# Semaphores cleared inside the next stage, output stores waited for a stage later, and norms by row tile with VectorE scaling

### Which function is being tuned?

```python
def rmsnorm(x, g):
    y = x * lax.rsqrt(jnp.mean(x * x, -1, keepdims=True) + 1e-6)
    return y * g

f  = rmsnorm(x, g_mix) @ w_in             # one projection, 7504 columns
x += concat[rwkv(f), sparse_attn(f)] @ w_out   # 16 + 16 heads of 64
x += cross_attend(rmsnorm(x, g_cross), mk, mv) # 4 heads of 128, 256 memory tokens
x += hier_moe(rmsnorm(x, g_ffn))          # one of 4 groups, then 2 of 8 experts
y  = rmsnorm(x, g_final)
```

### What does the change do?

`clear` goes. A stage's semaphores are kept in a list, and the SP of the next stage sets them back with `retire(sp)`, at the end of its own list or just ahead of its last waits; `project`, `experts` and `finish` have no such call, so the semaphores of `route`, `experts` and `finish` are not set back. The two stores named above are waited for in the next stage: `s_mkv` by DVE in `rwkv_core` before it writes to the place they are read from, `so_out` (now `s_so`) by POOL in `rwkv_finish`. There, the constants `heads` move from t6 to t4. `norm_to_features` goes tile by tile: square and root follow each other on ACT, and DVE scales, the next tile between its second and third read of a PSUM bank. `finish` takes each root behind its square, and the half sums are added when DVE comes to the third tile.

```diff
+    def retire(self, eng):
+        for z in self.past:
+            eng.sem_clear(z)
+        self.past = []
+
+    def next_stage(self):
+        (self.kept.push if self.past else lambda z: z.close())(self.past_stack.pop_all())
+        self.past, self.past_stack = self.live, self.stack
         self.live, self.stack = [], ExitStack()
...
 def norm_to_features(...)
+    eps = stats[:, 1, 0:1]
     def act(a):
         for t, m in enumerate(sizes):
             wait_x(a, t)
-            if t:
-                a.wait_ge(ssq, t)
             a.activation(junk[:m, :], x[:m, t, :], ACT.Square, accum_out=stats[:m, 0, t:t + 1]).then_inc(ssq, 1)
-        for t, m in enumerate(sizes):
-            a.wait_ge(msq, t + 1)
-            a.activation(stats[:m, 2, t:t + 1], stats[:m, 1, t:t + 1], ACT.Sqrt).then_inc(rtd, 1)
-        for t, m in enumerate(sizes):
-            a.wait_ge(rst, t + 1)
-            if by_row:
-                a.activation(out[:m, t, :].rearrange("m (k p) -> m k p", p=P), x[:m, t, :].rearrange("m (p k) -> m k p", p=P),
-                             ACT.Copy, scale=stats[:m, 3, t:t + 1]).then_inc(hrm, 1)
-            else:
-                a.activation(out[:m, t, :], x[:m, t, :], ACT.Copy, scale=stats[:m, 3, t:t + 1]).then_inc(hrm, 1)
+            a.wait_ge(ssq, t + 1)
+            a.wait_ge(eps_set, 1)
+            a.activation(stats[:m, 2, t:t + 1], stats[:m, 0, t:t + 1], ACT.Sqrt, scale=1.0 / D, bias=eps[:m, :]).then_inc(rtd, 1)
     def dve(v):
+        v.memset(eps, EPS).then_inc(eps_set, 1)
+        def scale(t):
+            m = sizes[t]
             v.wait_ge(rtd, t + 1)
             v.reciprocal(stats[:m, 3, t:t + 1], stats[:m, 2, t:t + 1]).then_inc(rst, 1)
+            v.wait_ge(rst, t + 1)
+            src, dst = x[:m, t, :], out[:m, t, :]
+            if by_row:
+                src, dst = src.rearrange("m (p k) -> m k p", p=P), dst.rearrange("m (k p) -> m k p", p=P)
+            v.tensor_scalar(dst, src, stats[:m, 3, t:t + 1], None, ALU.mult).then_inc(hrm, 1)
+        scale(0)
         for t, m in enumerate(sizes):
             for q in range(KT // 4):
+                if q == 2 and t + 1 < n:
+                    scale(t + 1)
                 v.wait_ge(tpm, 4 * t + q + 1)
...
 rwkv_prepare, sync
-            sp.wait_ge(s_mkv, 96)
+            retire(sp)
 rwkv_core, gpsimd
-            for i in range(2):
-                g.wait_ge(so_out[i], 16 * (len(EXPORTS) // 2))
 rwkv_core, vector
+                if k == 0:
+                    v.wait_ge(R["s_mkv"], 96)
 rwkv_finish
-    heads = view(t6.rearrange("p a b -> p (a b)"), 0, CONSTS["c_heads"].shape[1])
+    heads = view(t4.rearrange("p a b -> p (a b)"), 0, CONSTS["c_heads"].shape[1])
+        @block.gpsimd
+        def _(g):
+            for z in R["s_so"]:
+                g.wait_ge(z, 16 * (DB + 1))
 dsa_select, sync
             for t in range(3):
                 sp.wait_ge(s_kv[t], 48)
+            retire(sp)
 dsa_prompt, sync
             sp.dma_start(ao_d[:, :, 0:SP_], ao[:, :, :]).then_inc(S["s_aop"], 16)
+            retire(sp)
 sample_attention, sync
             sp.dma_start(ao_d[:, :, SP_:], ao[:, :, :]).then_inc(s_ao, 16)
+            retire(sp)
             sp.wait_ge(s_ao, 16)
...
 finish, scalar (inside the loop over the tiles)
+                a.wait_ge(sq, t + 1)
+                a.wait_ge(ms, 1)
+                if t == 2:
+                    a.wait_ge(sw, 3)
+                a.activation(st_[:, 2, t:t + 1], st_[:, 0, t:t + 1], ACT.Sqrt, scale=1.0 / D, bias=st_[:, 1, 0:1]).then_inc(rt, 1)
 finish, vector
+            v.memset(st_[:, 1, 0:1], EPS).then_inc(ms, 1)
+            v.wait_ge(s_g, 48)
             for t in range(3):
-                v.wait_ge(sq, t + 1)
                 if t == 2:
+                    v.wait_ge(sq, 3)
                     v.tensor_copy(swap[0:SS, :], st_[SS:P, 0, 2:3]).then_inc(sw, 1)
                     v.tensor_copy(swap[SS:P, :], st_[0:SS, 0, 2:3]).then_inc(sw, 1)
                     v.wait_ge(sw, 2)
                     v.tensor_tensor(st_[:, 0, 2:3], st_[:, 0, 2:3], swap[:, :], ALU.add).then_inc(sw, 1)
-                    v.wait_ge(sw, 3)
-                v.tensor_scalar(st_[:, 1, t:t + 1], st_[:, 0, t:t + 1], 1.0 / D, EPS, ALU.mult, ALU.add).then_inc(ms, 1)
-            v.wait_ge(s_g, 48)
-            for t in range(3):
                 v.wait_ge(rt, t + 1)
                 v.reciprocal(st_[:, 3, t:t + 1], st_[:, 2, t:t + 1]).then_inc(rc, 1)
```

More of the change, by code:

```diff
@@ L167, in build @@
                  "s_wlow": [sems.lasting(f"wmix{i}_low_in") for i in range(2)], "s_whigh": [sems.lasting(f"wmix{i}_high_in") for i in range(2)],
-                 "s_x1": sems.lasting("x1_in"), "s_wco": sems.lasting("wco_in"), "s_ck": [sems.lasting(f"ckk_in{i}") for i in range(4)]}
+                 "s_x1": sems.lasting("x1_in"), "s_mkv": sems.lasting("mem_out"), "s_so": [sems.of_pool_dma(f"so_out{i}") for i in range(2)], "s_wco": sems.lasting("wco_in"), "s_ck": [sems.lasting(f"ckk_in{i}") for i in range(4)]}
             with ExitStack() as tmp:
@@ L179, in build @@
                 project(ph, I, C, pj, rev_d, tp_d, bs_d, S)
-                sems.clear()
+                sems.next_stage()
                 dsa_select(ph, I, O, pj, rev_d, tp_d, bs_d, S)
-                sems.clear()
+                sems.next_stage()
                 dsa_prompt(ph, I, O, pj, tp_d, ao_d, S)
-                sems.clear()
+                sems.next_stage()
                 sample_attention(ph, I, O, C, pj, bs_d, ao_d, S)
-                sems.clear()
+                sems.next_stage()
             with ExitStack() as tmp:
@@ L222, in __init__ @@
         self.nc, self.live, self.stack = nc, [], ExitStack()
+        self.past, self.past_stack = [], ExitStack()
     def new(self, name):
@@ L257, in norm_to_features @@
 def norm_to_features(ph, tag, x, sizes, gain, ht, wait_x, tb, scratch, out=None, by_row=False):
-    nc, pool_dma_sem, sem, bank, cm, cw, pcol, prm, fr = ph
+    nc, pool_dma_sem, sem, bank, cm, cw, pcol, prm, fr, retire = ph
     junk, stats = scratch
     out = x if out is None else out
-    ssq, msq, rtd, rst, hrm, tpm, tpr = [sem(f"{tag}_{n}") for n in
-                                         ("squares", "mean", "root", "recip", "scaled", "turned", "taken")]
+    ssq, eps_set, rtd, rst, hrm, tpm, tpr = [sem(f"{tag}_{n}") for n in
+                                             ("squares", "eps", "root", "recip", "scaled", "turned", "taken")]
     n = len(sizes)
+    eps = stats[:, 1, 0:1]
     def act(a):
@@ L525, in rwkv_prepare @@
     eps, ssq, root, rstd = mst[:, 0:1], mst[:, 1:3], mst[:, 3:5], mst[:, 5:7]
-    mem_turned, mem_kept, mem_made, mem_taken, mem_ssq, mem_root, mem_rstd, mem_eps, s_mkv = [sem("mem_" + n) for n in (
-        "turned", "turned_kept", "tile_made", "tile_taken", "squares", "root", "recip", "eps", "out")]
+    mem_turned, mem_kept, mem_made, mem_taken, mem_ssq, mem_root, mem_rstd, mem_eps = [sem("mem_" + n) for n in (
+        "turned", "turned_kept", "tile_made", "tile_taken", "squares", "root", "recip", "eps")]
+    s_mkv = R["s_mkv"]
     hs = HeadSums(heads)
@@ L745, in rwkv_core @@
     so_turned, so_read = sem("so_turned"), sem("so_read")
-    so_out = [pool_dma_sem(f"so_out{i}") for i in range(2)]
+    so_out = R["s_so"]
     cch = sem("core_dve_chain")
```

34 lines of the change are left out of this document (14 added, 20 removed).

### What did one profiled run look like?

The page is one execution under the profiler, slowest core; times in us unless marked ns, Lnnn a source line. Parts: engine busy times, 40 slices in busy tenths (PEclk is TensorE's granted clock), DMA queues, the critical chain, the costliest instruction groups (busy, mean ns, idle before and its releaser), DMA issues. The chain is left out here.

```text
span 2729.8 us, 34745 instructions
## 1 busy us (share of the span) xinstructions
PE 2492.3 (91%) x13968; PEld 1388.3 (51%) x13968; DVE 721.3 (26%) x1328; ACT 446.8 (16%) x881; POOL 136.4 (5%) x180
## 2 busy tenths in 40 slices
PE   7999999999998978887999877999998999899996
PEld 4656765555555757776445545333343443333332
DVE  1044902121212745554301213021111121111112
ACT  2021013323323322221002220000000000000001
POOL 0000003001110022210000000000000000000000
PEclk9999999999998999997999977999999999999998
DMA  5612353777782211011442123999998999999995
GB/s 171 180 62 86 107 162 101 258 258 262 251 281 101 77 32 21 6 27 43 165 179 99 62 90 145 403 409 405 405 404 362 389 405 391 368 381 405 404 420 236
DMA packets 198790, 615.17 MB, mean 225 GB/s; under 512 B 37566, under 2 KB 113149, under 8 KB 147501
## 3 DMA queue, kind: packets, MB, share of 16 engines
q1 hardware_dynamic: 186045, 572.78, 54.8%
q0 software_dynamic: 10272, 35.96, 4.0%
q10 hardware_dynamic: 2320, 4.23, 0.4%
HBM read 600.66 MB, written 15.01 MB: 226 GB/s over the span
## 5 line engine op out<-in xcount | busy, mean ns | idle before, releaser
L360 PE MATMUL bank<-ht,w 128*128 128x320 f32 (+1 forms) x1888 | 565.1, 441 | 3.7 <-PEq L237 2.6
L2582 PE MATMUL bank<-wexp,fr 128*64 128x512 f32 x2048 | 449.6, 597 | 11.9 <-issue 10.4
L360 PEld LDWEIGHTS bank<-ht,w 128*128 128x128 f32 (+1 forms) x1888 | 341.5, 192 | 140.2 <-issue 29.1
L2582 PEld LDWEIGHTS bank<-wexp,fr 128*64 128x64 f32 x2048 | 146.8, 138 | 299.6 <-issue 298.4
L2635 PE MATMUL bank<-wexp,ut 128*64 128x512 f32 x1024 | 223.5, 594 | 11.5 <-ACT ut L2545 11.0
L2500 DVE TENSOR_TENSOR x<-x,bank 128x512 f32<-128x512 f32 x160 | 110.0, 688 | 390.9 <-PE bank L2594 382.9
L2635 PEld LDWEIGHTS bank<-wexp,ut 128*64 128x64 f32 x1024 | 72.0, 137 | 152.7 <-issue 136.5
L2562 PE MATMUL bank<-oh,hn 128*128 128x256 f32 x512 | 129.4, 396 | 8.1 <-DVE oh L2486 6.8
L1183 PE MATMUL bank<-work,fr 128*128 128x512 f32 x256 | 116.2, 613 | 7.0 <-DMA work<-in_w_out 6.0
L2594 PE MATMUL bank<-ys,sg 128*128 128x512 f32 x256 | 115.8, 606 | 2.0 <-ACT sg L2535 2.0
L2562 PEld LDWEIGHTS bank<-oh,hn 128*128 128x128 f32 x512 | 93.1, 192 | 46.3 <-issue 27.3
(11 more groups left out here) (425 smaller groups left out, 2474.3 us busy)
## 6 DMA issues: line engine op xcount, KB each, us to landing
wexp<-in_w_e SPq DMA_DIRECT2D x384, 1024.0 KB, 11.9
w<-in_w_in SPq DMA_DIRECT2D x29, 2048.0 KB, 8.8
work<-in_cache_k SPq DMA_DIRECT2D x64, 512.0 KB, 5.5
x<-in_cache_v POOLq DMA_DIRECT2D x64, 512.0 KB, 5.5
work<-in_w_out SPq DMA_DIRECT2D x4, 2048.0 KB, 19.6
work<-in_w_out SPq DMA_DIRECT2D x2, 4096.0 KB, 13.3
work<-in_w_cq SPq DMA_DIRECT2D x1, 4096.0 KB, 13.6
ckk<-in_cache_mem_k SPq DMA_DIRECT2D x8, 512.0 KB, 7.7
```

The lines of the kernel that those rows point to most:

```text
L360: ins = e.matmul(self.bank[self.bank_no[n]][:width, 0:TOK], self.w[:, c % 2, k, j:j + width], self.ht[:, k, :], start=(k == 0), stop=(k == ...
L2582: ins = e.matmul(half(bank[u // 4], a_), xg[buf][:, kk, P * h + SLOTS * a_:P * h + SLOTS * a_ + SLOTS], w[:, u % RING, a_, DE * k:DE * k + ...
```

### How fast was the old version?

| | |
|---|---|
| median of three executions | 2739.01 us |
| the profiled execution, its span | 2731.44 us, 2729.8 us |
| TensorE busy | 2492.3 us (91%) |
| TensorE's weight loads | 1388.3 us (51%) |
| VectorE busy | 721.3 us (26%) |
| ScalarE busy | 446.8 us (16%) |
| GpSimd busy | 136.4 us (5%) |
| transfers | 615.17 MB, mean 225 GB/s |

### What happened to the run time?

The edit saved 0.91% of the run time.

The changed kernel took 2713.48 us, the median of four executions (2711.66 to 2717.78), against 2740.07 for the kernel before on the same chip: a ratio of 0.9909 (95% interval 0.9890 to 0.9927). Timed again in a second series it was 0.9918 (0.9905 to 0.9932).

What follows compares the result with a forecast made beforehand. TensorE, busy 91% of the span, was taken as the bound, idle mainly at seams, norms and recurrent stage. Terms 13.2 + 0.2 + 0.95 + 1.0 - 1.0 + 2.7 = 17.05 us; 17 off 2739.01 gave 2722 us, range 2711 to 2731.

Steps and rivals of the forecast that it cites:

- Part 1: Seams between stages: clear blocks and their second barriers go, 13.2 us saved; first seam's TensorE idleness falls to 1.95 us.
- the three places named: Ends of selection, prompt and preparation, where SP is last and moved clears count: terms -1.25, -1.15 and +0.8 us.
- The step that failed: Expert stage: claimed untouched by the change, merely following its start.
- The rival of covered code fetch: Seams: clear blocks hid fetching of the next stage's first instructions, so only 1.15 us are left, 2738 us; chance 0.14.
- Part 2: Core's end: state stores waited for in the finish, POOL's drain stays; 0.2 us saved, bounds -0.8 and +4.
- Part 3: First norm, ahead of the projection: scaling on DVE lets TensorE start earlier; 0.95 us saved, bounds 0 and 1.6.
- The cap that I set by the fifth chunk: Projection tile 7 waits for weights issued at 82.76, landing at 91.36, leaving 0.95 of about 1.6 us.
- Part 4: Router's norm: strided scaling on DVE at 2.25 us; 1.0 us saved, bounds +3.85 and -3.4.
- the rival of dear strides: Router's norm: strided reads cost DVE ACT's 3.72 us too, term -3.4, total 2726 us; chance 0.10.
- Part 5: Last norm: half sums and root come after DVE's second scaling, third reciprocal and last store late; 1.0 us lost.
- Part 6: TensorE's clock: stays at upper level behind the first seam; 2.7 us saved, bounds 0 and 2.7, or -1.5.
- The slower rival: Recurrent core: 50 us more at TensorE's lower clock, mean 0.86, gives 2747 us; chance 0.06.

Runs made afterwards that it cites:

- `wait_back`: Changed kernel with the core's wait for its last state stores put back on POOL; run once, TensorE idles 5.6 us at that seam against 4.6.
- `seams_only`: Changed kernel with the old `norm_to_features` and `finish`, so only the seam edits; ratio to the kernel before 0.9926.
- `norms_only`: Kernel before with only the three new norms, all clear blocks and their barriers kept; ratio to the kernel before 1.0006.
- `before_pad40`: Kernel before with 20 small turns (40 TensorE instructions) added ahead of its expert loop, nothing else; ratio to the kernel before 0.9950.
- `pad20`: Changed kernel with 10 small turns (20 TensorE instructions) added ahead of the expert loop; ratio to the kernel before 0.9942.
- `last_on_sync`: Changed kernel with the core's last state store issued by SP instead of POOL; run once, TensorE idles 2.0 us there against 4.6, core stage 320.5 us.
- padding 40: Changed kernel with 20 small turns (40 TensorE instructions) added ahead of the expert loop; ratio to the kernel before 0.9894.
- 32 against 26: Changed kernel with 16 against 13 small turns (32 against 26 TensorE instructions) ahead of the expert loop; one execution each, expert stage 1017.7 against 1034.6 us.

### Why was the prediction right, and where it was right by luck?

**Part 1, seams.** Right: no second barrier, 11.4 us of idle time less at eight seams against 10.1 (10.5 without the 0.9 of SP's store), and SP last at the three places named. The clears there were put too low, so that selection's seam kept all of its 2.6 us where 0.35 less were forecast. The first seam shows 1.0 us and not 1.95, by SP's wait of 0.9 that did not come again: luck. Mix agrees to 0.1 us; the finish gained 1.0 us beyond its term, with 1.5 us less at the lower clock.

**The step that failed** is "the expert stage is not touched by the change and follows its start". Its work is not, but its place in TensorE's program is, and a loop that turns back pays for that place. Its term should have been 7 us, not 1.1. The profile of before showed it: 10.4 us of "issue" at two points of a stage with one loop, which the prediction passes over. The rival of covered code fetch looked for the fetch at the seams; there it fell (1.0 us idle behind the first, nothing new elsewhere).

**Part 2.** Right that the drain stays and goes with the landing; the term is 1.0 us by `wait_back` instead of 0.2, within the bounds.

**Part 3.** The scaling took 1.29 us (predicted 1.3), the first product stands at 27.22 us, 1.16 earlier. But these products ran longer than before, 10.32 us for 32 against 8.84. The window from 26.8 to 30.2 us after:

```profile
26.80:30.20 3.40, 2.98 (x6) 1.60 (x7) 0.64 (x2) 0.00 (x0) 0.00 (x0) 0.50 0.13 29
```

The clock was at 0.50 there and cost about 1.5 us (10.32 against 8.84), so this profile shows no gain of the norm in the projection. All eleven runs above have such a stretch of 3.4 to 6.8 us between 25 and 34 us in their profiles, those with the old norm too; the profile of before alone had none. With it in both, the new norm starts the products 1.28 us earlier (`seams_only` starts at 28.50). How much of it reaches the stage's end the profiles don't tell: the stage took 112.3 us in `seams_only` and 110.2 to 113.3 in the nine with single barriers and the new norm. The cap that I set by the fifth chunk did not bind: SP issued it at 81.94, 0.8 earlier.

**Part 4.** DVE's strided scaling, after:

```profile
1613.56 1.98 DVE L289 TENSOR_SCALAR hn<-x,stats 128x2048 f32<-128x2048 f32 x1
```

1.98 us against 2.25 estimated, 1.29 unstrided and 3.72 on ACT. The stride costs DVE half as much again, so the Trainium skill's note on cachelines (SBUF — State Buffer, "Door 1: The DMA port swizzle") points the right way. It gives no size for the penalty, and the figure that the prediction read from it, near ACT's, was not measured; the rival of dear strides falls. The router's products start 1.8 us earlier in their stage, and 0.4 us of it reach the stage's end.

**Part 5.** As worked out. Three short operations lie between the second scaling and the third reciprocal, which runs 6.01 us after the first instead of 4.93.

```profile
2703.37 0.15 DVE L2710 COPY swap<-stats 64x1 f32<-64x1 f32 x1
2703.55 0.15 DVE L2711 COPY swap<-stats 64x1 f32<-64x1 f32 x1
2703.73 0.16 DVE L2713 TENSOR_TENSOR stats<-stats,swap 128x1 f32<-128x1 f32 x1
2704.33 0.16 DVE L2715 RECIPROCAL stats<-stats 128x1 f32<-128x1 f32 x1 [0.44 <-ACT stats L2701]
```

The stage grew by 0.6, not 1.0. The three norms together are below what these runs resolve: -2 to +5 us alone.

**Part 6.** Half right. With 1.0 us of idleness left at the first seam the clock stayed at its upper level behind it, in all nine profiles that have 1.0 to 1.2 us there; where 2.2 us or more were left (before, `norms_only`, `before_pad40`, `wait_back`) it fell for 3.4 to 6.8 us. That gave the selection stage its 2.5 us. But the fall appeared elsewhere: after 2.6 us of unchanged idleness at the next seam from 392.1 to 395.5, and prompt, sample and core have 3.4, 3.3 and 3.5 us more at 0.50 than the profile of before; at half of that each, 5 us, they come to what these three lack. Cross and experts have 3.4 and 6.8 us less; in cross TensorE's busy time fell by 2.5 us (102.1 to 99.7), which is what that stage gained beyond its clear block. Over the span the time at 0.50 fell from 240.8 to 234.4 us only. The slower rival needed a mean of 0.86 in the core; it is 0.93.

Why the medians are 20.7 to 26.6 us apart and the profiles 19.8 is not settled. The profiled execution of before (2731.44) was faster than each of the four timed ones (up to 2743.19), and in other series the longer executions show the lower mean clock (`norms_only`: 2722.8 us of span at 0.956, 2737.9 at 0.953), but which stage it falls in can't be read without their profiles.

### What carries over to other kernels?

Ask about every "issue" row of the bounding engine before calling a stage untouched: an edit that changes the number of instructions ahead of a loop moves the loop in its code pieces, and here two places of the loop differed by up to 17 us, as much as the edit itself was worth (16 us by `pad20`). Before crediting a change, pad it back to the old place. At a seam, ask which engine drains last and what it has in flight: clears belong where their engine waits anyway, and a store near a seam on an engine whose drain doesn't have to wait for it.

### What did the runs show of the hardware that was not expected?

- A backward branch of TensorE's queue cost 6.0 and 6.4 us when taken and 0.08 when not; pieces of 16 KB of code came 6 us apart behind it, whatever the clock, so that a stall gets shorter where the work ahead of it is slower.
- POOL's drain goes with the landing of the transfers that POOL issued: in the sample stage it ended 2.66 us behind the last landing in all thirteen traces. With nothing in flight it still took 1.5 us behind POOL's last work (`wait_back`, `last_on_sync`). SP's drain does not wait: in `last_on_sync` it took 0.38 us and was over at 1276.8, while the store issued at 1275.70 took 2.6 us to land.
- A stall costs more than its length: without its stalls of 10.1 to 11 us the expert stage was 15.6 us shorter (padding 40 against 20), 16.9 (32 against 26) and 12.6 (`before_pad40` against before). It spent 23.1 to 23.5 us at the lower clock in the four runs with stalls of 9.9 to 11 us, and 6.1 to 13.8 in the four without any. From 1.0 to 4.6 us of stalls there is no such order (10.2 to 18.7 us).
